# Taking the unused TensorE products out of three places of an RWKV-7 stage

## The chip, the cores and the metric

The kernel runs on one core of a Trainium2 chip, as one launch in float32. The metric is the device time of one execution in microseconds (us). Three executions without a profile gave 2859.68, 2867.43 and 2867.85 us, a median of 2867.43 us.

## The reference

The reference is two transformer-like blocks over 256 tokens of width 1024. The first is twice (differential attention, dilated window attention, gated mix, MLP). The second mixes the tokens with a Hyena convolution and an RWKV-7 recurrence, and then sends them through 16 experts, of which each takes 32 tokens. The RWKV part, which the change is in, is a recurrence over the tokens, run forwards and backwards, first over a context (its last state is the start state) and then over the tokens themselves:

```python
def step(S, inp):
    w_t, k_t, v_t, a_t, b_t = inp[:5]
    sa = jnp.einsum('bhij,bhj->bhi', S, a_t)
    S = S * w_t[:, :, None, :] + sa[..., None] * b_t[:, :, None, :] + v_t[..., None] * k_t[:, :, None, :]
    y = jnp.einsum('bhij,bhj->bhi', S, inp[5]) if emit else None
    return S, y

S, ys = lax.scan(step, state0, xs, reverse=reverse)
```

It has 8 heads with states of 64 x 64.

## The kernel before

The engines' programs are written out by hand, each in its own order, and they meet at semaphores. TensorE's results go to eight PSUM banks in one fixed order of jobs; `start` waits until the job eight places earlier has been emptied, `finish` counts a bank as full, and `emptied(pe, key)` is a wait until the job `key` has been copied out by VectorE (DVE) or ScalarE (ACT).

The RWKV stage (1460 to 1750 us of the profile, and a tail) treats the recurrence in chunks of 128 tokens. There are four groups g = 0 to 3 (context forwards and backwards, tokens forwards and backwards) with two chunks each. `rwkv_steps` (L282) gives the order of the steps, and each engine walks through it. In one turn of its loop (L305) the next group's triangular matrices are inverted, while the earlier group q = g - 1 has its state carried through its two chunks. What matters here is the middle of a turn:

- `S0`: DVE scales the state (L1466) and counts `state_scaled` up.
- `U0` (L1854): 32 products into two banks, two for each of four pairs of heads and each half: 128x64 from the scores and 64x64 from the state, recorded at L1869. ACT copies both banks (L1069).
- `U` (L1872): 16 products of the inverse with that copy, at L2659. ACT copies the bank (L1162).
- `spread` (L1806): constants spread the 8x8 blocks; DVE solves them in a chain of small operations (L1438 and L1445) that ends with `blocks_solved`.
- `widen` (L1812): 32 products of a 32-row operand, at L2659; DVE masks the four banks (L1452).
- `S` (L1900): the state's update, at L1911; DVE adds it (L1482) and decays it (L1484). `Y` (L1883, recorded at L1897) makes outputs, for q = 2 and 3 alone.
- `T` (transposes, at L2671), `AK`, `W`, `XT` (L2659): the inversion of the next group. `BK` (L1847) is transposes too.

For the turn of g = 1 to 3 the order on TensorE is: `S0` and `BK` of chunk 0, `U0` of chunk 0, `BK` of chunk 1, `pick`, `U` of chunk 0, `spread`, `S` of chunk 0, `spread`, `U0` of chunk 1, `U` of chunk 1, `widen`, `Y` (if q = 2), `S` of chunk 1, then `T`, `AK`, `W` and so on. So each turn has a `U0` of chunk 0 and one of chunk 1, of equal products. After the turns, `U0` and `U` of q = 3 stand between products of the gates.

`keep_busy(b, n)` (L1708) issues n products of the identity with 512 columns of constants, with start=True, into a bank that the step has just begun. The step's own products overwrite the bank, so nothing reads them. One call of the program is two instructions in the trace, at L1711. It is called at six places: in `widen` for g = 0 (two products, L1817), in `U0` of chunk 1 for g below 3 (two, L1859), in `U` of chunk 1 for g below 3 (one, L1875), and behind the stage at L1968 (four), L1975 (three) and L1998 (nine).

```python
def keep_busy(b, n):

    for _ in range(n):
        nc.tensor.matmul(b[:, :], ident, cst[:, 0:512], start=True, stop=True)
```

SP issues the weights' transfers in order, each when the last job of the chunk that held its slot is done (L2123, L2132).

Of the kernel before, what the change touches and what calls it, by code (L numbers as in the profile page):

```python
# [680 lines left out]
def build(nc, t, out):  # L681
# [24 lines left out]
    with ExitStack() as ctx:  # L706
# [955 lines left out]
        def second_tensor(pe, start, finish, chunk, product, four_sums, turn, columns, norm, normed, done):  # L1662
# [25 lines left out]
            for tt in range(TT):  # L1688
                b = start(("zt", tt))
# [5 lines left out]
            for m in range(4):  # L1695
                b = start(("fZ", m))
# [5 lines left out]
            for ct in range(CT):  # L1702
                b = start(("iy", ct))
# [4 lines left out]
# [4 lines that stand above are left out]
# [12 lines left out]
            for what, g, *at in rwkv_steps():  # L1724
# [10 lines left out]
                if what == "vt":  # L1735
                    pe.wait_ge(value_mixed, g + 1)
                    vz = ar(mixed_tile(SEQS[g], "v"), CT, SEQ)
                    for tt in range(TT):
                        b = start(("vt", g, tt))
# [3 lines left out]
                elif what == "kk":  # L1743
                    b = start(("kk", g))
# [48 lines left out]
                elif what == "XT":  # L1793
                    lev, tile = at
                    b = start((what, g, *at))
                    emptied(pe, ("W", g, lev, tile))
                    for p in range(CT):
                        mm = product(b[:, p * P:(p + 1) * P], [(w_of(tile)[:, p], xt_of(g, tile)[:, p])])
                    finish(mm)
                elif what == "pick":  # L1800
                    b = start((what, g))
                    for tile in range(4):
                        pe.wait_ge(inverse_begun, 4 * g + tile + 1)
                        mm = product(b[32 * tile:32 * tile + 32, 0:P], [(const(C_PICK + 32 * p, 32), xt_of(g, tile)[:, p]) for p in range(CT)])
                    finish(mm)
                elif what == "spread":  # L1806
                    b = start((what, g, *at))
                    emptied(pe, ("pick", g))
                    for i, k in enumerate(solve_order(g)[at[0]]):
                        mm = product(b[:, i * P:(i + 1) * P], [(const(C_SPREAD + P * k), picked)])  # L1810
                    finish(mm)
                elif what == "widen":  # L1812
                    if at[0]:
                        continue
                    banks = [start((what, g, tile), tile) for tile in range(4)]
                    if g == 0:
                        keep_busy(banks[0], 2)  # L1817
                    pe.wait_ge(blocks_solved, g + 1)
                    for p in range(CT):
                        mms = []  # L1820
                        for tile in range(4):
                            part = slice(32 * tile, 32 * tile + 32)
                            mms.append(product(banks[tile][:, p * P:(p + 1) * P],
                                               [(cst[part, C_WIDEN + P * p:C_WIDEN + P * (p + 1)], solved[part])]))
                    for mm in mms:
                        finish(mm)
                elif what == "W6":
                    near, far = pars if d == 0 else pars[::-1]
                    b = start((what, g, *at))
                    emptied(pe, ("T", g, 5, 2 * at[0] + 1))  # L1830
                    for par in range(2):
                        tile = 2 * at[0] + par
                        for p in range(CT):
                            o = 256 * par + 64 * p
                            mm = product(b[far, o:o + 64], [(mt_of(tile)[near, p, far], x_of(tile)[near, p, near])])
                    finish(mm)
                elif what == "XT6":
                    near, far = pars if d == 0 else pars[::-1]
                    b = start((what, g, *at))
                    emptied(pe, ("W6", g, at[0]))  # L1840
                    for par in range(2):
                        tile = 2 * at[0] + par
                        for p in range(CT):
                            o = 256 * par + 64 * p
                            mm = product(b[near, o:o + 64], [(w_of(tile)[far, p, 0:64], xt_of(g, tile)[far, p, far])])
                    finish(mm)
                elif what == "BK":  # L1847
                    _, tok = chunk_tokens(g, at[0])
                    for half, x in (("bT", ops[1]), ("kT", ops[2])):
                        b = start((half, g, *at))  # L1850
                        for p in range(CT):
                            mm = turn(b[:, p * P:(p + 1) * P], x[:, p, tok])
                        finish(mm)
                elif what == "U0":  # L1854
                    cc, tok = chunk_tokens(g, at[0])
                    vt = ar(R_VT + 1024 * (g // 2), TT, CT, P)[:, cc]
                    banks = paired(what, g, at[0])
                    if g < 3 and at[0] == 1:
                        keep_busy(banks[0], 2)  # L1859
                    emptied(pe, ("AK", g, at[0], 1))  # L1860
                    pe.wait_ge(state_scaled, 2 * g + at[0] + 1)
                    for p in range(CT):
                        for i in range(2):
                            mms = []
                            for par in range(2):
                                part = pars[par]
                                a, c = ((score_of("AK", 2 * at[0] + par)[:, p], vt[:, p, part]),
                                        (ops[0][part, p, tok], state_in[part, p]))[i]
                                mms.append(nc.tensor.matmul(banks[par][:, p * 64:(p + 1) * 64], a, c, start=(i == 0), stop=(i == 1)))  # L1869
                    for mm in mms:  # L1870
                        finish(mm)
                elif what == "U":  # L1872
                    b = start((what, g, *at))
                    if g < 3 and at[0] == 1:
                        keep_busy(b, 1)  # L1875
                    emptied(pe, ("XT6", g, at[0]))
                    emptied(pe, ("U0", g, at[0], 1))
                    for par in range(2):
                        for p in range(CT):
                            o = 256 * par + 64 * p  # L1880
                            mm = product(b[:, o:o + 64], [(xt_of(g, 2 * at[0] + par)[:, p], first_u[:, par, p])])
                    finish(mm)
                elif what == "Y":  # L1883
                    cc, tok = chunk_tokens(g, at[0])
                    vt = ar(R_VT + 1024 * (g // 2), TT, CT, P)[:, cc]
                    banks = paired(what, g, at[0])
                    emptied(pe, ("RK", g, at[0], 1))
                    emptied(pe, ("U", g, at[0]))
                    for p in range(CT):
                        for i in range(3):  # L1890
                            mms = []
                            for par in range(2):
                                part, tile = pars[par], 2 * at[0] + par
                                a, c = ((state_in[part, p], ops[3][part, p, tok]),
                                        (solved_u[:, par, p], score_of("RB", tile)[:, p]),
                                        (vt[:, p, part], score_of("RK", tile)[:, p]))[i]
                                mms.append(nc.tensor.matmul(banks[par][part, p * P:(p + 1) * P], a, c, start=(i == 0), stop=(i == 2)))  # L1897
                    for mm in mms:
                        finish(mm)
                elif what == "S":  # L1900
                    cc, _ = chunk_tokens(g, at[0])
                    vt = ar(R_VT + 1024 * (g // 2), TT, CT, P)[:, cc]
                    btT, ktT = (turned_operands(at[0])[:, i] for i in range(2))
                    b = start((what, g, *at))
                    emptied(pe, ("U", g, at[0]))
                    for p in range(CT):
                        for i in range(2):
                            for par in range(2):
                                part = pars[par]
                                a, c = ((btT[:, p, part], solved_u[:, par, p]), (ktT[:, p, part], vt[:, p, part]))[i]  # L1910
                                mm = nc.tensor.matmul(b[part, p * 64:(p + 1) * 64], a, c, start=(i == 0), stop=(i == 1))  # L1911
                    finish(mm)
# [79 lines left out]
            b = start(("affT", 0))  # L1992
# [1037 lines left out]
```

## Time and profile before

| what | value |
|---|---|
| profiled execution, device time | 2864.11 us |
| its span from first to last instruction | 2862.3 us |
| granted TensorE clock, mean over the span | 0.931 |
| TensorE busy | 2540.6 us (89%) |
| VectorE, ScalarE, GpSimd busy | 889.2, 530.2, 108.5 us |
| RWKV stage, 1460 to 1750 us | TensorE busy 268.22 of 290.00 us, clock 0.94 |
| experts, from 1940 us | TensorE busy 699.89 of 922.00 us, DMA share 0.98 |

PE is TensorE's matrix products, PEld its weight loads, which run beside them. PEclk is the granted clock as a share: 1.00 is 2.4 GHz and 0.50 is 1.2 GHz. An idle time in square brackets is put down to what ended it. The span is 1.8 us shorter than the execution's time.

### The profile page before, as it was taken

How to read it: one execution, taken by the hardware profiler on the slowest of the kernel's cores; microseconds unless marked ns; L12 is line 12 of the kernel's file. 1: busy time of each engine (PE TensorE's matmuls, PEld its weight loads, DVE VectorE, ACT ScalarE, POOL GpSimd, SP SyncE). 2: the span in 40 equal slices, each digit the busy share in tenths (PEclk: the TensorE clock that was granted, in tenths of full speed). 3: DMA queues.
4: the chain of work that ended last, by engine and by line, in shares of the span. 5: the costliest groups of instructions: out<-in, count | busy, mean ns of one | idle time of the engine just before them, and what ended most of it. 6: DMA issues, size and time to landing. Idle time of an engine off the chain costs nothing.

```text
span 2862.3 us, 36896 instructions
## 1 busy us (share of the span) xinstructions
PE 2540.6 (89%) x15550; PEld 1802.8 (63%) x15550; DVE 889.2 (31%) x1581; ACT 530.2 (19%) x1055; POOL 108.5 (4%) x118
## 2 busy tenths in 40 slices
PE   6999989999999899999989999999777777767876
PEld 4757678887758678887658889865333333323433
DVE  2543524301634512222466652331111111111112
ACT  2115411001116311001234432121000000000001
POOL 0100000000100010000011110000000000000000
PEclk9999999999999999999999999999888787888789
DMA  7325547635332364363000001567999999999998
GB/s 307 124 103 235 221 147 297 233 147 206 118 129 92 133 227 158 147 264 114 30 1 1 1 2 60 206 236 302 428 429 428 428 428 428 429 429 429 429 428 366
DMA packets 48786, 666.85 MB, mean 233 GB/s; under 512 B 5530, under 2 KB 5701, under 8 KB 7584
## 3 DMA queue, kind: packets, MB, share of 16 engines
q1 hardware_dynamic: 46656, 656.65, 56.5%
q0 software_dynamic: 2016, 8.53, 0.9%
q8 instruction: 90, 1.47, 0.2%
q14 instruction: 24, 0.20, 0.0%
HBM read 664.11 MB, written 1.05 MB: 232 GB/s over the span
## 4 chain that ended last, share of the span: by engine, by line
PE 65%; DMA 25%; DVE 7%; ACT 2%; issue 1%; POOL 0%; DVEq 0%; ACTq 0%; POOLq 0%
PE bank L2659 52%; DMA ring<-exp_w 21%; PE bank L2667 6%; DMA arena<-exp_w 3%; PE bank L2671 2%; PE bank L2881 2%; DVE arena L2389 1%; PE bank L1869 1%; DMA arena<-x 1%; PE bank L2688 1%; DVE hT L2537 1%; PE bank L1897 1%; ACT hT L2195 0%; ACT arena L2320 0%; PE bank L2901 0%
## 5 line engine op out<-in xcount | busy, mean ns | idle before, releaser
L2659 PE MATMUL bank<-hT,ring 128*128 128x256 f32 (+2 forms) x3232 | 739.1, 388 | 6.3 <-ACT hT L2195 6.3
L2659 PEld LDWEIGHTS bank<-hT,ring 128*128 128x128 f32 x3232 | 607.0, 192 | 138.9 <-issue 63.3
L2667 PE MATMUL bank<-ring,arena 128*32 128x512 f32 (+1 forms) x2496 | 317.5, 650 | 171.1 <-DMA ring<-exp_w 157.0
L2659 PE MATMUL bank<-arena,ring 128*128 128x256 f32 x1600 | 351.5, 382 | 6.7 <-POOL arena L2167 2.8
L2659 PEld LDWEIGHTS bank<-arena,ring 128*128 128x128 f32 x1600 | 304.8, 191 | 50.2 <-POOL arena L2167 3.6
L2667 PEld LDWEIGHTS bank<-ring,arena 128*32 128x32 f32 x2496 | 87.5, 128 | 357.1 <-issue 202.7
L2659 PEld LDWEIGHTS bank<-vec,arena 128*128 128x128 f32 x1344 | 179.9, 215 | 81.1 <-issue 79.0
L2659 PE MATMUL bank<-arena 64*128 64x128 f32 (+4 forms) x1156 | 203.4, 376 | 12.6 <-DVE arena L1417 6.2
L2667 PE MATMUL bank<-arena 128*32 128x256 f32 (+1 forms) x1568 | 162.1, 556 | 43.1 <-DMA arena<-exp_w 42.7
L1610 DVE COPY arena<-bank 128x512 f32<-128x512 f32 x64 | 44.2, 691 | 479.9 <-PE bank L2667 479.9
L2659 PE MATMUL bank<-vec,arena 128*128 128x32 f32 (+2 forms) x1344 | 185.9, 291 | 8.1 <-ACT arena L2200 4.7
L2659 PEld LDWEIGHTS bank<-arena 64*128 64x128 f32 (+1 forms) x1156 | 136.4, 196 | 71.4 <-issue 55.6
L2667 PEld LDWEIGHTS bank<-arena 128*32 128x32 f32 x1568 | 56.8, 127 | 129.8 <-issue 61.8
L2494 DVE RECIPROCAL arena<-arena 128x512 f32<-128x512 f32 x28 | 93.9, 3353 | 116.4 <-ACT arena L2248 116.4
L2659 PE MATMUL bank<-ring 128*128 128x128 f32 (+1 forms) x1024 | 111.0, 269 | 2.0 <-DVE ring L1427 1.8
L2659 PEld LDWEIGHTS bank<-ring 128*128 128x128 f32 (+1 forms) x1024 | 107.8, 184 | 4.8 <-DVE ring L1427 2.2
L2659 PE MATMUL bank<-ring,hT 128*128 128x512 f32 (+1 forms) x256 | 97.5, 539 | 0.0
L1216 ACT ACTIVATE arena<-bank 128x512 f32<-128x512 f32 x64 | 38.2, 597 | 290.6 <-PE bank L2667 290.6
L2659 PEld LDWEIGHTS bank<-ring,hT 128*128 128x128 f32 x256 | 48.6, 190 | 48.4 <-issue 46.9
L1632 DVE TENSOR_TENSOR arena<-arena,bank 128x256 f32<-128x256 f32 (+1 forms) x90 | 45.8, 509 | 99.6 <-PE bank L2659 99.1
L1248 ACT ACTIVATE arena<-bank 128x128 f32<-128x128 f32 x64 | 17.7, 277 | 311.2 <-PE bank L2659 311.2
L1069 ACT ACTIVATE ring<-bank 128x512 f32<-128x512 f32 x112 | 61.0, 603 | 75.7 <-PE bank L2659 52.2
(314 smaller groups left out, 1982.6 us busy)
## 6 DMA issues: line engine op xcount, KB each, us to landing
ring<-exp_w SPq DMA_DIRECT2D x125, 2048.0 KB, 26.3
arena<-exp_w SPq DMA_DIRECT2D x66, 2048.0 KB, 25.9
ring<-w_in SPq DMA_DIRECT2D x38, 2048.0 KB, 7.9
ring<-ada_w SPq DMA_DIRECT2D x24, 2048.0 KB, 7.8
ring<-w_mlp_up SPq DMA_DIRECT2D x16, 2048.0 KB, 7.7
ring<-w_mlp_down SPq DMA_DIRECT2D x16, 2048.0 KB, 7.8
ring<-mod_w SPq DMA_DIRECT2D x12, 2048.0 KB, 7.7
ring<-w_out SPq DMA_DIRECT2D x6, 2048.0 KB, 7.7
```

The source lines that it names most:

```text
L1069: free(sc.activation(out_, b, ACT.Identity), key)
L1216: done(sc.activation(raw_row(2 * q), b[:, :], ACT.Identity), ("up1", k0, q))
L1610: done(v.tensor_copy(raw_row(2 * q + 1), b[:, :]), ("up3", k0, q))
L1632: done(v.tensor_copy(acc, new) if k0 == 0 else v.tensor_tensor(acc, acc, new, ALU.add), key)
L1869: mms.append(nc.tensor.matmul(banks[par][:, p * 64:(p + 1) * 64], a, c, start=(i == 0), stop=(i == 1)))
L1897: mms.append(nc.tensor.matmul(banks[par][part, p * P:(p + 1) * P], a, c, start=(i == 0), stop=(i == 2)))
L2389: ins = v.scalar_tensor_tensor(out=row, in0=w[:, k], scalar=of(k), in1=row, op0=ALU.mult, op1=ALU.add)
L2494: chain(v.reciprocal(rs, rs))
L2659: mm = nc.tensor.matmul(out_, a, b, start=(i == 0), stop=(i == len(pairs) - 1))
L2667: mm = nc.tensor.matmul(o, a, b, start=(i < 4), stop=(i >= len(pairs) - 4))
L2671: return nc.tensor.transpose(out_, in_, ident[0:in_.shape[0], 0:in_.shape[0]])
L2881: mm = nc.tensor.matmul(banks[i][:, 0:SEQ], w[:, k, i * P:(i + 1) * P], ar(A_OA, 8, SEQ)[:, k], start=(k == 0), stop=(k == KT - 1))
```

## The change

The three calls of `keep_busy` within the RWKV stage go: in `widen`, `U0` and `U`. Those behind the stage stay, and so does everything else. Lines behind L1815 move up by two, four and six.

```diff
@@ -1813,8 +1813,6 @@
                     banks = [start((what, g, tile), tile) for tile in range(4)]
-                    if g == 0:
-                        keep_busy(banks[0], 2)
                     pe.wait_ge(blocks_solved, g + 1)
@@ -1855,8 +1853,6 @@
                     banks = paired(what, g, at[0])
-                    if g < 3 and at[0] == 1:
-                        keep_busy(banks[0], 2)
                     emptied(pe, ("AK", g, at[0], 1))
                     pe.wait_ge(state_scaled, 2 * g + at[0] + 1)
@@ -1871,8 +1867,6 @@
                     b = start((what, g, *at))
-                    if g < 3 and at[0] == 1:
-                        keep_busy(b, 1)
                     emptied(pe, ("XT6", g, at[0]))
                     emptied(pe, ("U0", g, at[0], 1))
```

## Rows read from the trace of the kernel before

**Rows 1.** Page, part 4: shares of the chain that ended last.

```profile
PE 65%; DMA 25%; DVE 7%; ACT 2%; issue 1%; POOL 0%; DVEq 0%; ACTq 0%; POOLq 0%
```

**Rows 2.** Stretches by stage: length, each engine's busy time, PEclk, DMA share, GB/s.

```profile
1460.00:1750.00 290.00, 268.22 (x2681) 242.94 (x2682) 175.75 (x325) 110.88 (x210) 40.82 (x32) 0.94 0.01 1
1940.00:2862.00 922.00, 699.89 (x5448) 337.06 (x5440) 141.53 (x315) 87.87 (x226) 1.89 (x1) 0.83 0.98 418
```

**Rows 3.** Instructions of L1711: duration ns min/median/max, first and last start us.

```profile
L1711 PE MATMUL bank<-cst x54: 592/592/697, 1475.1 to 1928.8; 128*128 128x512 f32 x54
```

**Rows 4.** Timeline of PE around `widen` of g = 0: start, us, instructions, [idle before].

```profile
1475.11 1.88 PE L1711 MATMUL bank<-cst 128*128 128x512 f32 x4
1481.30 2.09 PE L2659 MATMUL bank<-rope,cst 32*128 32x128 f32 x32 [4.31 <-DVE rope L1445]
```

**Rows 5.** Stretches of PE alone: length, PE busy (instructions), PEclk, DMA share, GB/s.

```profile
1480.60:1487.40 6.80, 5.25 (x47) 0.50 0.00 0
1531.50:1535.20 3.70, 3.70 (x32) 1.00 0.01 2
1535.20:1538.60 3.40, 3.40 (x22) 0.50 0.02 5
...
1547.00:1551.00 4.00, 3.95 (x33) 1.00 0.00 0
...
1606.80:1610.30 3.50, 3.47 (x30) 1.00 0.00 0
1610.30:1613.70 3.40, 3.40 (x19) 0.50 0.00 0
...
1622.40:1626.30 3.90, 3.90 (x33) 1.00 0.00 0
...
1679.50:1682.00 2.50, 2.48 (x22) 0.99 0.00 0
1682.00:1688.80 6.80, 6.80 (x43) 0.50 0.00 0
...
1700.00:1703.70 3.70, 3.70 (x34) 1.00 0.00 0
```

**Rows 6.** Timeline of PE and ACT, `U0`, `U` and `widen`, q = 0, chunk 1.

```profile
1547.05 0.63 PE L1869 MATMUL bank<-arena,ring 128*128 128x64 f32 x4 [0.20 <-DVE hT L1466]
...
1550.85 1.12 PE L1711 MATMUL bank<-cst 128*128 128x512 f32 x2
1550.95 0.66 ACT L1069 ACTIVATE hT<-bank 128x256 f32<-128x256 f32 x2 [8.08 <-PE bank L1869]
...
1551.81 1.91 PE L2659 MATMUL bank<-hT,ring 128*128 128x64 f32 x16
...
1553.65 1.17 PE L2659 MATMUL bank<-rope,cst 32*128 32x128 f32 x32
```

**Rows 7.** Timeline of DVE and PE before `U0`, q = 2, chunk 1.

```profile
1698.97 0.42 DVE L1466 TENSOR_TENSOR hT<-hT,stat 128x256 f32<-128x256 f32 x1
...
1699.86 0.55 PE L1869 MATMUL bank<-arena,ring 128*128 128x64 f32 x4
```

**Rows 8.** Timeline of PE: `U0` of q = 2, chunk 0, and the transposes behind it.

```profile
1680.44 0.66 PE L1869 MATMUL bank<-arena,ring 128*128 128x64 f32 x4
...
1681.40 0.66 PE L1869 MATMUL bank<-arena,ring 128*128 128x64 f32 x4
...
1682.61 1.11 PE L1869 MATMUL bank<-arena,ring 128*128 128x64 f32 x4
...
1684.28 1.97 PE L2671 MATMUL bank<-cst,arena 128*128 128x128 f32 x8
```

**Rows 9.** Timeline of PE, second turn: the second `AK` and the `W` behind.

```profile
1636.49 1.16 PE L2659 MATMUL bank<-arena 64*128 64x128 f32 x16 [1.96 <-DVE hT L1482]
1637.58 5.46 PE L2659 MATMUL bank<-ring 128*128 128x128 f32 x32
...
1644.95 3.84 PE L2659 MATMUL bank<-ring 128*128 128x128 f32 x32
```

**Rows 10.** Timeline of SP: the first weights loaded after the stage.

```profile
1751.49 45.76 SPq L2132 DMA_DIRECT2D ring<-w_in  x4
```

## Prediction

> **What bounds the kernel now.** I read the chain of waits first: 65% of the span ends with TensorE and 25% with a transfer [rows 1]. The stretches by stage show which is where. In the RWKV stage TensorE is busy for 268.22 of 290.00 us and the transfers' share is 0.01; among the experts the transfers' share is 0.98 [rows 2]. The change is in the first of these, where nothing streams, so only TensorE and the engines that it waits for count. What is late there reaches the end in full: the first weights behind the stage are issued at 1751.49 us [rows 10], by a wait for jobs of this stage, and from there on every transfer waits for a slot that a later job frees. I see no earlier start that could absorb a delay.
>
> Then the instructions of the fillers: 54 at L1711, median 592 ns [rows 3]. The source has 2 + 6 + 3 calls in the three places and 16 behind, so two instructions a call, and 22 of the 54 go.
>
> The third view is the granted clock, by stretches of a few microseconds [rows 5]. Each turn has two equal `U0`, and only that of chunk 1 has fillers around it. In chunk 0 the clock fell from 2.4 to 1.2 GHz at the end of, or within, `U0` in all three turns: TensorE had been busy for 3.70 of 3.70, 3.47 of 3.50 and 2.48 of 2.50 us, and then stood at 0.50 for 3.4, 3.4 and 6.8 us. In chunk 1 the clock stayed at 1.00 through all three `U0` (stretches from 1547.00, 1622.40 and 1700.00). So before the change the trace holds the experiment already, with the fillers as the difference, if also with other neighbours: `BK` follows in chunk 0, `U` and `widen` in chunk 1.
>
> **The change part by part.** *Fillers in `widen`, g = 0.* The four instructions end at about 1477.0 and TensorE then waits for the DVE's chain until 1481.30, 4.31 us [rows 4]. The whole filler lies in a wait that lasts anyway, so taking it out saves 0. The clock was at 0.50 from 1480.60 to 1487.40 all the same [rows 5]: it fell although the fillers were there. An earlier fall would lie in idle time. The worst is that in an execution where `widen` now runs at full speed it would not: 2.09 us [rows 4] against 1.17 us in the next turn [rows 6], 0.9 us. A gain is excluded, since the wait's end is DVE's. I take 0, with 0 to +0.9 kept.
>
> *Fillers in `U0`, chunk 1, as work.* In the first turn `U0` starts at 1547.05 behind 0.20 us of idle that DVE's L1466 ends [rows 6]; the filler was done by then and hid there. In the third turn L1466 ends at 1699.39 (1698.97 + 0.42) and `U0` starts at 1699.86 [rows 7]. Of these 0.47 us a hand-over takes some 0.2 (as from ACT's copy to `U`: 1551.61 to 1551.81 [rows 6]), so the filler delays `U0` by about 0.3 us. Saved: 0.3 us in one turn, 0 in two.
>
> *Filler in `U`, as work.* It is issued at 1550.85, when `U0` ends. ACT copies `U0`'s banks from 1550.95 for 0.66 us, and `U` starts at 1551.81 [rows 6], 0.2 us behind that copy. The filler is hidden by the copy: saved 0.
>
> *What the fillers covered.* Without them TensorE idles for about 2 us before `U0`, runs the 32 thin products, idles 0.9 us, runs `U`. By rows 5 I take it that the clock falls within `U0`, in the middle as the likeliest. The price, from the same instructions at both levels:
> - `U0`: a quarter takes 0.96 us at 1.00 (1680.44 to 1681.40) and 1.67 us at 0.50 (1682.61 to 1684.28) [rows 8], 0.71 more. Half of it low is 1.4 us, all of it 2.8 us, none 0.
> - `U`: 1.84 us (1551.81 to 1553.65) [rows 6]; no row has it low. The nearest are `U0`'s quarter (ratio 1.74) and `widen` (1.79); bounds 0 and a doubling, +1.8. I take 1.85, the upper part of these, since both ratios hold some work that overlaps: +1.6 us.
> - `widen`: 1.17 against 2.09 us [rows 4, 6]: +0.9 us.
>
> Together 3.9 us until `widen` is done. Why low so long: at the first place the clock stayed at 0.50 through all of `widen` and 4 us past it [rows 4, 5], and behind the third `U0` of chunk 0 it stayed low through the 1.97 us of `BK`'s transposes too [rows 5, 8]. Behind `widen` DVE leads (masks and sums, until L1482): in the second turn TensorE has 1.96 us of idle before the second `AK` [rows 9], and the first turn runs the same steps. That cover takes what `S` and `T` lose at 1.2 GHz. A dense group that lay in 3.4 us of low clock took 5.46 us against 3.84 [rows 9], 1.6 us more; if two such stretches followed `widen`, 3.2 - 1.96 = 1.2 us a turn would come on top. The third turn has no such wait, but dense `Y` products that should bring the clock back; there I add nothing and take the 0.3 us off.
>
> Sum: 3.9 + 3.9 + (3.9 - 0.3) + 0 = 11.4 us more. The profiled execution has 2864.11 us, within the three shown and 3.3 us under their median. I put the sum on the middle of all four, (2864.11 + 2867.43) / 2 = 2865.8: **2877 us**.
>
> A rule speaks against this sum. The Trainium skill, "TensorE: Matmul & The Clock Gate", section "Why this matters for your kernels", puts drops of the clock down to idle gaps between bursts of matmuls, and asks for short gaps alone. By that rule the 2 us before `U0` and the 0.9 us behind it would leave the clock up and the sum would be -0.3 us. The trace does not agree: the clock fell right behind 3.70 of 3.70 us busy.
>
> **The rivals.**
> - *Short falls.* The clock falls, but each low stretch is 3.4 us, as behind two of the three `U0` of chunk 0 [rows 5]. At the 1.6 us of such a stretch, three of them less 0.3 us give +4.5: 2870 us. For it: two rows of three. Against it: there transposes followed, here `U` and `widen`.
> - *The clock holds* (the other side: not slower). `U` behind `U0` is enough work, or neighbours and not the fillers made the difference. Then only the 0.3 us is left: 2865.5 us. It decides at one point, the granted clock between 1547 and 1554. For it: no row shows these very steps without fillers. Against it: three falls of three at the same 32 products in rows 5.
> - *Deeper falls.* `U0` is low as a whole, and `S` and `T` outlast DVE: 2.8 + 1.6 + 0.9 + 1.2 = 6.5 us a place, less 0.3, some +19.2: 2885 us.
> - That the change does less than it says I rule out by the count: no wait stands in the removed lines, and L1711 must fall from 54 to 32.
>
> **How the numbers follow.** Forecast 0.60, short falls 0.20, clock holds 0.12, deeper falls 0.05, else 0.03. What a measurement of this kernel can tell from no change is about 0.3%, 8.6 us, so slower begins at 2876.0. The forecast's own spread is 2873 to 2882: a fall at the end of `U0` gives 2.5 us a place, one at its start 5.3, and the first place up to 0.9. Its middle lies above 2876, so I count 0.49 of its 0.60 as slower and 0.11 as no change. Slower: 0.49 + 0.05 = 0.54. Same: 0.11 + 0.20 + 0.12 = 0.43. Faster: 0.03, the scatter of the executions alone (2859.68 to 2867.85). The range takes in the forecast, most of the short falls and some of the deeper ones, 2867 to 2885 us, and leaves out the clock that holds.
>
> **What would show it.** L1711 x32, from 1900 us on alone. In the three `U0` of chunk 1 the clock at 0.50 from within or right behind them until `T`, with `U` at some 3.4 us and `widen` at 2.1; the step from `spread`'s end to `widen`'s end 4 us longer in each turn; the stage behind unchanged but shifted. DVE's 1.96 us idle cover on TensorE shrinks. The first place shows the same wait, 6.2 us long, ended by L1445. Wrong would be: PEclk 1.00 through `U` and `widen` (the clock holds), or 1.00 again before `widen` (short falls), or a stretch of experts that takes the delay back.

## The result, and the profile after

Without the fillers of the RWKV stage the kernel takes 2877.43 us (median of six executions, 2875.64 to 2881.84) against 2863.18 us before (six, 2859.68 to 2867.85). The ratio is 1.0048 with a 95% interval of 1.0037 to 1.0059: slower by about 14 us. The profiled execution has a span of 2874.6 us against 2862.3, 12.3 us more, and a mean granted clock of 0.922 against 0.931. Lines behind L1815 have moved: L1869 is now L1865, L2659 is L2653, L2671 is L2665, L1911 is L1905, L1897 is L1891.

The stretch by stage comes first, with the columns of [rows 2]. The stage now ends some 12 us later, so its stretch is 12 us longer.

```profile
1460.00:1762.00 302.00, 273.69 (x2688) 252.64 (x2688) 175.66 (x329) 110.87 (x211) 40.80 (x32) 0.88 0.01 1
1952.30:2874.00 921.70, 698.50 (x5448) 336.28 (x5440) 141.67 (x315) 87.88 (x226) 1.89 (x1) 0.83 0.98 418
```

In the stage the clock fell from 0.94 to 0.88, while DVE's and ACT's busy time is what it was. The experts are as in [rows 2]: nothing is taken back there. Of the fillers, those behind the stage are left, half a microsecond each as in [rows 3]:

```profile
L1711 PE MATMUL bank<-cst x32: 592/592/1061, 1910.6 to 1939.9; 128*128 128x512 f32 x32
```

The timeline of TensorE in the first turn, chunk 1, answers to [rows 6].

```profile
1545.68 0.63 PE L1865 MATMUL bank<-arena,ring 128*128 128x64 f32 x4 [1.92 <-DVE hT L1466]
...
1547.57 1.11 PE L1865 MATMUL bank<-arena,ring 128*128 128x64 f32 x4
...
1551.81 3.64 PE L2653 MATMUL bank<-hT,ring 128*128 128x64 f32 x16 [0.83 <-ACT hT L1069]
1555.38 2.09 PE L2653 MATMUL bank<-rope,cst 32*128 32x128 f32 x32
1557.40 1.98 PE L1905 MATMUL bank<-arena 128*64 128x64 f32 x32
1559.31 2.85 PE L2665 MATMUL bank<-cst,ring 128*128 128x128 f32 x16
1562.09 1.16 PE L2653 MATMUL bank<-arena 64*128 64x128 f32 x16
1563.80 1.16 PE L2653 MATMUL bank<-arena 64*128 64x128 f32 x16 [0.55 <-DVE hT L1482]
```

Where a filler stood there is now idle time, 1.92 us before `U0` and 0.83 before `U`, and the waits are ended by DVE's L1466 and ACT's copy. The loss is in the durations: the third group of `U0` takes 1.11 us in place of 0.66, `U` 3.64 in place of 1.91, `widen` 2.09 in place of 1.17. The stretches of TensorE, with the columns of [rows 5], name the cause:

```profile
1545.70:1547.40 1.70, 1.70 (x16) 1.00 0.00 0
1547.60:1550.90 3.30, 3.30 (x18) 0.50 0.00 0
1551.80:1555.40 3.60, 3.59 (x20) 0.50 0.02 5
1555.40:1557.40 2.00, 2.00 (x33) 0.50 0.00 0
...
1626.40:1629.40 3.00, 3.00 (x25) 1.00 0.00 0
1629.50:1639.60 10.10, 9.27 (x90) 0.50 0.01 2
...
1705.10:1707.90 2.80, 2.80 (x24) 1.00 0.00 0
1708.00:1718.10 10.10, 9.27 (x74) 0.50 0.01 2
1762.50:1765.90 3.40, 3.40 (x30) 1.00 0.85 342
1766.00:1769.30 3.30, 3.30 (x19) 0.50 0.99 417
```

In all three turns the clock goes to 0.50 within `U0` and is back only behind `widen`, with TensorE busy for nearly all of the time. The last two rows are a fourth fall, at the end of `U0` of the fourth group, which neither kernel fills and where the clock had held before:

```profile
1752.90:1756.70 3.80, 3.80 (x33) 1.00 0.88 345
```

### The profile page after: what moved, and what is told of

Read it like the earlier page. It is cut to its first block, busy times and chain, and to the rows that moved or that the text cites. A ratio compares the mean times of both kernels' runs of the same rounds, so it can differ in the third digit from the quotient of the medians.

```text
span 2874.6 us, 36852 instructions
## 1 busy us (share of the span) xinstructions
PE 2543.2 (88%) x15528; PEld 1811.1 (63%) x15528; DVE 888.3 (31%) x1581; ACT 529.7 (18%) x1055; POOL 108.5 (4%) x118
## 4 chain that ended last, share of the span: by engine, by line
PE 65%; DMA 24%; DVE 7%; ACT 2%; issue 1%; POOL 0%; DVEq 0%; ACTq 0%; POOLq 0%
PE bank L2653 52%; DMA ring<-exp_w 20%; PE bank L2661 6%; DMA arena<-exp_w 3%; PE bank L2665 2%; PE bank L2875 2%; PE bank L1865 1%; DVE arena L2383 1%; DMA arena<-x 1%; PE bank L2682 1%; DVE hT L2531 1%; PE bank L1891 1%; ACT hT L2189 0%; ACT arena L2314 0%; PE bank L2895 0%
## 5 line engine op out<-in xcount | busy, mean ns | idle before, releaser
L2653 PE MATMUL bank<-hT,ring 128*128 128x256 f32 (+2 forms) x3232 | 748.0, 392 | 8.8 <-ACT hT L2189 6.3
L2653 PEld LDWEIGHTS bank<-hT,ring 128*128 128x128 f32 x3232 | 614.9, 195 | 140.9 <-issue 61.5
L2653 PE MATMUL bank<-arena,ring 128*128 128x256 f32 x1600 | 349.1, 380 | 6.7 <-POOL arena L2161 2.7
L2653 PEld LDWEIGHTS bank<-arena,ring 128*128 128x128 f32 x1600 | 303.1, 190 | 49.5 <-POOL arena L2161 3.5
L2653 PEld LDWEIGHTS bank<-vec,arena 128*128 128x128 f32 x1344 | 178.4, 214 | 82.9 <-issue 76.6
L2653 PE MATMUL bank<-arena 64*128 64x128 f32 (+4 forms) x1156 | 205.7, 380 | 10.4 <-DVE arena L1417 6.2
L2653 PE MATMUL bank<-vec,arena 128*128 128x32 f32 (+2 forms) x1344 | 184.4, 290 | 9.0 <-ACT arena L2194 5.5
L2653 PEld LDWEIGHTS bank<-arena 64*128 64x128 f32 (+1 forms) x1156 | 138.6, 199 | 69.7 <-issue 55.8
L2653 PE MATMUL bank<-ring 128*128 128x128 f32 (+1 forms) x1024 | 108.1, 265 | 4.2 <-DVE ring L1427 4.1
L2653 PEld LDWEIGHTS bank<-ring 128*128 128x128 f32 (+1 forms) x1024 | 104.6, 180 | 7.3 <-DVE ring L1427 3.8
L2653 PE MATMUL bank<-ring,hT 128*128 128x512 f32 (+1 forms) x256 | 97.5, 539 | 0.0
L2653 PEld LDWEIGHTS bank<-ring,hT 128*128 128x128 f32 x256 | 48.6, 190 | 48.4 <-issue 46.9
```

Source lines behind the costliest of these rows:

```text
L2653: mm = nc.tensor.matmul(out_, a, b, start=(i == 0), stop=(i == len(pairs) - 1))
```

## The experiments

The theory: the fillers, products of 512 columns, keep the clock at 2.4 GHz over the thin products of `U0` and `U` (64 columns). Rivals: the first place matters; one of the two fillers is enough; any work in the gaps would do; fillers are queued work that costs something itself. Each kernel was timed against the kernel before; of each, one profiled execution was read. The ratio of a run is not exactly that of its two medians.

### Only the fillers of U0 and U taken out

```diff
-                    if g < 3 and at[0] == 1:
-                        keep_busy(banks[0], 2)
...
-                    if g < 3 and at[0] == 1:
-                        keep_busy(b, 1)
```

> The fillers of U0 and U go, those of widen stay. Theory (the dense columns of the fillers hold the granted clock over the thin products of U0 and U): as the whole change, 10 to 14 us over before, with the clock at 0.50 from within U0 of chunk 1 through U and widen in all three turns, U about 3.6 us and widen 2.1. Rival (the place in widen carries the loss): 0 to 2 us over before, U 1.9 us.

2882.08 against 2865.36 us, ratio 1.0059 (1.0046 to 1.0072). The whole loss is there with the fillers of `widen` in place; 16.7 us between the medians are more than the 10 to 14 expected. In the stretches the clock stood at 0.50 for longer in the first two turns than in the third, and for 10.10 us in the fourth:

```profile
1549.50:1563.00 13.50, 12.67 (x108) 0.50 0.01 1
1628.00:1641.40 13.40, 12.57 (x106) 0.50 0.00 1
1709.90:1720.00 10.10, 9.27 (x74) 0.50 0.01 2
1767.90:1778.00 10.10, 9.32 (x57) 0.50 0.61 260
```

### Only the fillers of widen taken out

```diff
-                    if g == 0:
-                        keep_busy(banks[0], 2)
```

> Only the two products in widen of the first group go. Theory: they lie in a wait that DVE's chain ends in any case, and the clock falls there with them too; 0 to 1 us over before, nothing that can be measured. Rival (they delay the clock's fall, so that part of widen and T runs faster with them): 1 to 3 us over before.

2867.51 against 2864.18 us, ratio 1.0009 (1.0000 to 1.0019). By the ratio that is 2.6 us, where the theory gave 0 to 1 and the rival 1 to 3. The timeline of the place shows nothing gained or lost in it; it answers to [rows 4] and to the `T` of before:

```profile
1484.25 3.47 PE L2671 MATMUL bank<-cst,ring 128*128 128x128 f32 x16 [0.85 <-DVE ring L1452]
```

Without the fillers of `widen`:

```profile
1481.58 2.09 PE L2657 MATMUL bank<-rope,cst 32*128 32x128 f32 x32 [5.44 <-DVE rope L1445]
1484.49 3.37 PE L2669 MATMUL bank<-cst,ring 128*128 128x128 f32 x16 [0.82 <-DVE ring L1452]
```

The wait for L1445 is longer by the filler that stood in it, and `widen` runs at the low level as before. It grew by 1.13 us, from 4.31 to 5.44, and not by the filler's whole 1.88, as `spread` ahead of it ended later in this execution. Set against the trace of before, instruction by instruction, this execution is 0.4 us ahead at 1800 us, behind the stage, and what it is longer by lies further on. If the place costs anything, it is under 0.2%; the interval begins at no difference.

### The change once more, beside these

The edit is the change itself.

> The whole change, once more beside the other kernels of this set. Theory: its difference to before is that of the run without the fillers of U0 and U (some 12 to 17 us) plus nothing for the first place. Rival (taking out the first place gains or costs on its own): the two differ by more than 3 us.

2880.22 against 2864.18 us, ratio 1.0050 (1.0037 to 1.0064). That is below the 1.0059 of the run that keeps `widen`'s fillers, within both intervals. So the two runs together show no part of the loss in the first place.

### Only the filler ahead of U0, and only the one ahead of U

```diff
-                    if g < 3 and at[0] == 1:
-                        keep_busy(banks[0], 2)
```

> Only the two products ahead of U0 of chunk 1 go; the one ahead of U and those in widen stay. Theory: about 2 us of idle ahead of thin products let the clock fall within U0; the filler ahead of U then runs at the low level (1.7 us in place of 0.9) and is no longer hidden by ACT's copy; 8 to 12 us over before. Rival (the filler behind U0 is enough to hold the clock): 0 to 2 us over before, the clock at 1.00 through U and widen.

2882.12 against 2865.36 us, ratio 1.0063 (1.0050 to 1.0076): as much as with both gone, and more than was expected. The timeline of its first turn shows why the filler that was left did not help:

```profile
1552.10 0.69 PE L1867 MATMUL bank<-hT,arena 64*128 64x64 f32 x4
1552.72 2.07 PE L1711 MATMUL bank<-cst 128*128 128x512 f32 x2
1554.59 3.52 PE L2657 MATMUL bank<-hT,ring 128*128 128x64 f32 x16
```

The clock has fallen before it, so it takes 1.87 us up to the start of `U` (1552.72 to 1554.59) where it took 0.96 (1550.85 to 1551.81 [rows 6]), outlasts ACT's copy and delays `U` itself.

```diff
-                    if g < 3 and at[0] == 1:
-                        keep_busy(b, 1)
```

> Only the one product ahead of U of chunk 1 goes; the two ahead of U0 and those in widen stay. Theory: U0 starts at the high level, is thin to its end, and the clock falls at its end or within U in most turns, later than without any filler; 4 to 7 us over before. Rival (the fillers ahead of U0 are enough): 0 to 1 us over before, the clock at 1.00 through U and widen.

2872.71 against 2865.36 us, ratio 1.0023 (1.0014 to 1.0033), 6.6 us by the ratio and 7.4 between the medians, where 4 to 7 were expected. In the first turn `U0` runs through at the high level, and the clock falls behind it:

```profile
1547.50:1551.30 3.80, 3.80 (x32) 1.00 0.00 0
1552.70:1559.40 6.70, 6.70 (x78) 0.50 0.01 2
```

In the third turn it is the same; in the second the clock fell in the last quarter of `U0`, though its fillers stood there. So neither filler is enough by itself: without the first the clock falls in `U0`, without the second in `U` or at the end of `U0`.

### Thin fillers for as long

```diff
+            def thin_busy(b, n):
+
+                for _ in range(n):
+                    nc.tensor.matmul(b[:, 0:32], ident, cst[:, 0:32], start=True, stop=True)
...
-                        keep_busy(banks[0], 2)
+                        thin_busy(banks[0], 8)
...
-                        keep_busy(b, 1)
+                        thin_busy(b, 4)
```

> The fillers of U0 and U are exchanged for thin ones that keep TensorE busy for as long: 8 and 4 products of 32 columns in place of 2 and 1 of 512 (at two instructions a product some 1.8 and 0.9 us at the high level). Those in widen stay. Theory (dense columns count, not a busy engine): the clock falls in U0 in all three turns as without fillers; 8 to 14 us over before. Rival (idle gaps alone let the clock fall): the gaps are filled, the clock stays at 1.00 and the time is that of before, within 2 us.

2879.23 against 2865.36 us, ratio 1.0054 (1.0041 to 1.0066). The timeline of its first turn, and two of its stretches:

```profile
1542.99 1.87 PE L1716 MATMUL bank<-cst 128*128 128x32 f32 x16
1545.08 0.63 PE L1874 MATMUL bank<-arena,ring 128*128 128x64 f32 x4 [0.22 <-DVE hT L1466]
...
1546.96 1.11 PE L1874 MATMUL bank<-arena,ring 128*128 128x64 f32 x4
```

```profile
1543.50:1546.90 3.40, 3.18 (x29) 1.00 0.02 5
1547.00:1560.50 13.50, 13.50 (x111) 0.50 0.00 0
```

The thin fillers take 1.87 us as the dense ones took 1.88, and leave the same 0.2 us of idle before `U0`. Still the clock fell after 3.18 of 3.40 us busy, and stood at 0.50 for 13.50 us in which TensorE was busy throughout. So filling the gap is not what holds the clock: fillers of 512 columns held it, and fillers of 32 columns that take as long did not. This sets the theory apart from the rival of gaps. The two kinds of filler differ in one thing more: in 1.87 us the thin ones load weights 16 times and the dense ones 4 times. No run separates columns from weight loads.

### The third turn alone

```diff
-                    if g < 3 and at[0] == 1:
+                    if g < 2 and at[0] == 1:
                         keep_busy(banks[0], 2)
...
-                    if g < 3 and at[0] == 1:
+                    if g < 2 and at[0] == 1:
                         keep_busy(b, 1)
```

> The fillers of U0 and U go in the third turn alone. Theory: a third of the loss, 3 to 6 us over before, with the clock at 1.00 through U0, U and widen of the first two turns and at 0.50 in the third. Rival (one turn's loss is taken up elsewhere in the stage): under 2 us.

2873.12 against 2862.82 us, ratio 1.0035 (1.0022 to 1.0048): some 10 us, where 3 to 6 were expected. The stretches show the fall where it should be and one more. (The 0.95 in the first two turns is a fall behind `widen`, in the `W` of [rows 9]; `U` and `widen` ran at 1.00.)

```profile
1542.00:1560.00 18.00, 15.83 (x175) 0.95 0.01 2
1617.00:1635.00 18.00, 15.83 (x174) 0.95 0.00 1
...
1698.10:1708.20 10.10, 9.27 (x74) 0.50 0.01 2
1756.20:1759.40 3.20, 3.20 (x17) 0.50 1.01 430
```

Set against the trace of before, instruction by instruction, the third turn from `U0` to `T` loses 4.2 us, as in the change itself. Then the fourth group, which has the same instructions in both kernels, loses 3.2 us more, about half of it at the fall in the last row. The profiled execution has 2867.66 us, near the lowest of the six (2867.42 to 2878.60), so where the higher ones lost the rest stays open.

### More fillers than before

These keep all fillers of before and put dense ones into more waits.

```diff
                     if g == 0:
-                        keep_busy(banks[0], 2)
+                        keep_busy(banks[0], 5)
...
-                    if g < 3 and at[0] == 1:
+                    if g < 3 and at[0] == 1 or g == 2:
                         keep_busy(banks[0], 2)
...
                     banks = paired(what, g, at[0])
+                    fill = {("NT", 0): 4, ("NT", 2): 1, ("AK", 2): 2}.get((what, g), 0)
+                    if at[0] == 0:
+                        keep_busy(banks[0], fill)
                     pe.wait_ge(prep_done, g + 1)
```

> All fillers of before stay, and more are put into four waits in which the clock fell: five products in place of two in widen of the first group, four ahead of NT of the first group, one ahead of NT and two ahead of the first AK of the third group, two ahead of U0 of chunk 0 of the third group. Theory (dense columns in idle time cost nothing and keep the clock up): 3 to 7 us under before, with the clock at 1.00 through widen and T of the first group. Rival (the fillers are queued work and delay what follows, or DVE leads there anyway): within 2 us of before, or above it.

2862.25 against 2864.18 us, ratio 0.9991 (0.9983 to 1.0000). At the first place it does what was expected:

```profile
1472.23 4.46 PE L1711 MATMUL bank<-cst 128*128 128x512 f32 x10
1478.42 1.17 PE L2662 MATMUL bank<-rope,cst 32*128 32x128 f32 x32 [1.74 <-DVE rope L1445]
1480.45 2.42 PE L2674 MATMUL bank<-cst,ring 128*128 128x128 f32 x16 [0.85 <-DVE ring L1452]
```

`widen` takes 1.17 us in place of 2.09 and `T` 2.42 in place of 3.47. In the second turn, though, the clock fell behind `U0` of chunk 1 with all the fillers of before in place, and some 4 us went there:

```profile
1614.50:1618.70 4.20, 4.00 (x33) 1.00 0.00 0
1618.80:1629.10 10.30, 10.30 (x90) 0.50 0.01 2
```

By 1750 us of before the stage is 6.4 us ahead of where it entered all the same; then the clock falls behind `U0` of the fourth group, and a stretch of 10.10 us at 0.50 takes back 4.2 us. The time missed the 3 to 7 us expected: it is 1.9 us under before between the medians and 2.6 by the ratio, and at the rival's bound of 2.

Two variants with fillers at thin steps where TensorE hardly waits, each as an edit of the kernel just shown:

```diff
-                    if g < 3 and at[0] == 1 or g == 2:
-                        keep_busy(banks[0], 2)
+                    if g < 3 or at[0] == 0:
+                        keep_busy(banks[0], 2 if at[0] == 1 or g == 2 else 1)
```

> As the run with more fillers, and one product ahead of U0 of chunk 0 in the first, second and fourth turn, where TensorE hardly waits. Theory: each costs up to 0.9 us of TensorE's own time and keeps the low stretch of 3.4 us (1.6 us) away in part of the cases; 0 to 3 us under the run with more fillers. Rival (one product ahead is too little for the thin products behind it): 1 to 2.5 us over the run with more fillers.

2865.41 against 2864.18 us, ratio 0.9995 (0.9983 to 1.0007), not under the run with more fillers, where 0 to 3 us under it were expected. The falls are in other places: in the third turn its clock was 0.72 from 1694 to 1712 us, though all fillers stood there.

```diff
-                    if g < 3 and at[0] == 1 or g == 2:
+                    if g < 3 and at[0] == 1 or g >= 2 and at[0] == 0:
                         keep_busy(banks[0], 2)
```

> As the run with more fillers, and two products ahead of U0 of chunk 0 of the fourth group, where its clock fell (4.2 us lost there). Theory: the low stretch behind it goes, for some 1.4 us of TensorE's own time; 1 to 4 us under the run with more fillers, so 3 to 6 us under before. Rival (a low stretch kept away in one place falls in another, since thin steps stand all along the stage): within 2 us of the run with more fillers.

2860.04 against 2862.82 us, ratio 0.9990 (0.9979 to 1.0001). The fourth group's clock is at 1.00 (1742 to 1765 us), as expected; the time is within what the rival gave. The second turn fell as in the run with more fillers. No version is clearly under the kernel before.

Over all profiles, `U0`, `U` and `widen` of chunk 1 stand in 17 turns with the three dense products of before: the clock held through 14 of them, and fell in one turn each of the three kernels with more fillers. In the 13 turns without any, or with thin ones in their place, it fell every time. So the dense fillers make the difference, but they do not hold the clock in every execution of the steps.

## Why the prediction was right

The mechanism was right: as work the fillers cost the stage next to nothing, and without them the clock falls. That the sum and the total came so close is partly luck, as the sizes below show.

**What bounds the stage.** Right: the delay of the stage arrives at the end in full. Instruction by instruction the change is 0.76 us ahead of before as it enters the stage (1464 us of before) and 11.07 us behind at 1800 us, so the stage costs 11.8 us; the span differs by 12.3.

**Fillers as work.** Right at the three places. The first wait is still ended by L1445; it is 5.44 us long, not the 6.2 expected, as `spread` ended later here too. `U0` still follows L1466 by the hand-over, 1.92 us of idle ending where 0.20 did, and the 0.3 us expected in the third turn came: the change is 5.56 us behind when the filler would begin and 5.24 when `U0` does. `U` follows ACT's copy in either kernel.

**The price of the clock.** Right as to what is paid, and only partly right as to the sizes. The third turn shows all of it, first in before and then in the change:

```profile
1704.55 1.91 PE L2659 MATMUL bank<-hT,ring 128*128 128x64 f32 x16
...
1707.49 0.44 PE L1897 MATMUL bank<-arena,hT 64*64 64x128 f32 x4
...
1712.23 1.97 PE L2671 MATMUL bank<-cst,ring 128*128 128x128 f32 x16
```

```profile
1705.10 0.63 PE L1865 MATMUL bank<-arena,ring 128*128 128x64 f32 x4 [1.24 <-DVE hT L1466]
...
1710.51 3.64 PE L2653 MATMUL bank<-hT,ring 128*128 128x64 f32 x16 [0.83 <-ACT hT L1069]
...
1716.11 0.69 PE L1891 MATMUL bank<-arena,hT 64*64 64x128 f32 x4
...
1721.75 1.97 PE L2665 MATMUL bank<-cst,ring 128*128 128x128 f32 x16
```

`U` and `widen` went as forecast in all three turns: together +2.7 us where 1.6 + 0.9 stood, `U` at 3.64 us by its row against 1.91, without a row at the low level to go by. `U0` was sized right only in the first turn, where the clock fell in its middle: +1.4 us up to the start of `U`. In the other two turns it fell in the last quarter, and the loss is 0.5 and 0.7 us. `Y` with `S` behind it in the third turn, at which nothing was added, lost 0.9 us. From `U0` to the second `AK` the first turn takes 18.12 us against 14.10, +4.0; the second 17.26 against 14.10, +3.2; the third, from `U0` to `T`, 16.65 against 12.37, +4.3, less the 0.3. Sum 11.2 against the 11.4 predicted: `U0` too large by 1.6 us, the rest too small by nearly as much. In the second turn the `W` that took 5.46 us low [rows 9] took 3.84, and that 1.6 us is given back; in the first turn a `W` further on lost as much. This exchange was not in the sum, and it cancelled.

**Cover behind widen.** Right: the 1.96 us of idle shrank to 0.55 and 1.21 and took what `S` and `T` lost.

**What the sum lacked.** The stage behind was taken to be unchanged but shifted. It was not: the fourth group's `U0` held its clock before and fell in the profile of the change, 1.6 us; with the fillers of `U0` and `U` out and in the change once more it was 4.2 us. It also fell in the run with more fillers, so the removal is not its only cause. Ahead of the second and the first `U0` of chunk 1 the change gained 0.9 us in all, where other stretches were low. A part of the 14 us between the medians that is more than the 11.8 of the profiles may lie there; the executions without a profile can't show it. The total hides this: the prediction started from 2865.8 us, 2.6 above the median of before in the result (2863.18), and added 11.4 where 14.2 were measured. That 2877 met 2877.43 so closely is luck.

**The rule and the rivals.** Against the clock that holds, the prediction set three falls of three `U0` without fillers. It left out the fourth group's two, also without fillers, through which the clock held in before (the row at 1752.90 above, and 1.00 through the one at 1772). So this argument was weaker than it stood there, and the forecast rested on `U0` of chunk 1 being like that of chunk 0. The runs bear the forecast out, not this count. The rule of the Trainium skill ("TensorE: Matmul & The Clock Gate", section "Why this matters for your kernels") that names idle gaps between bursts gave no change. The trace does not agree: with the gaps filled by thin products and TensorE busy for 13.50 of 13.50 us, the clock stood at 0.50. The clock did not hold, and the falls were not short: 10 us and more in each turn, as in the forecast. Both these rivals fell on PEclk in `U` and `widen`, the rows that the prediction had named. The deeper falls failed as well: no `U0` was low as a whole, and DVE's wait covered `S` and `T`.

## What to carry to other kernels

Products that nobody reads can be worth their place: look at what a filler covers, and at the granted clock of the steps behind it, before you count it as waste. Price such a filler by the same instructions at both levels of the clock in one trace; which steps will lie in the low stretch is the uncertain part. Here fillers of 512 columns helped and thin ones of the same duration did not, and a filler had to come before the clock fell: one that came after ran at half speed and was queued work. Look at every place where the same steps run, too: a count of cases that leaves out some of them proves less than it seems to.

## What was not expected of the hardware

A TensorE without idle time can stand at 1.2 GHz: 13.50 us busy of 13.50 at 0.50, in a stretch of thin fillers, `U0`, `U`, `widen` and the steps behind. One filler of 512 columns between two thin steps was not enough to bring the clock back (1.87 us at the low level, and `U` behind it still at 3.52 us). The dense fillers of before do not always hold the clock either: 1.00 through `U0` and 0.50 for 10.30 us behind it, with all of them in place, in the second turn of the kernel with more fillers. And low stretches move: with the same instructions in the fourth group, the clock held in the kernel before and in those without one filler (that of `widen`, or that of `U`), and fell in seven of the other profiles, one of them with more fillers than before.
